# Loading and transposing the tokens in column quarters between the input weight tiles of a hybrid attention, recurrent and expert kernel

### Which function is being tuned?

```python
xn = rms_norm(x, norm_mix[0])
hcat = xn @ w_in                      # 256x1024 @ 1024x704
cq, ckv, k_rope = split(hcat, 384, 256, 64)
q  = rms_norm(cq, g_qa) @ w_qb
kv = rms_norm(ckv, g_kva) @ w_kvb
...                                   # q/k norms, rotary embedding, block-causal attention, @ w_o
x = x + attention                     # then the SwiGLU, the recurrent layer and the experts
```

### Which lines change?

Four transfers of 128 tokens x 512 columns become four of 256 tokens x 256 columns, each with a semaphore of its own. The first goes ahead of everything on SP's list, the others ahead of units 1, 3 and 5. PE transposes quarters 0 and 1 ahead of step 0, quarter 2 after step 1, quarter 3 after step 3. The runs of `warm` go from 6 and 9 to 2, 8 and 4. ACT and DVE take per quarter first its two column blocks, then its two weight units. `norm_squares` and `norm_scale`, which want the whole of `x`, go behind unit 7 on both engines, and on DVE the angle chain goes with them. The transpose of the gain rows moves from behind step 4 to behind step 5 and from PSUM bank 7 to bank 6.

```diff
         def _(sp):
+            def load_x(b):
+
+                at = slice(2 * b * P, 2 * (b + 1) * P)
+                sp.dma_start(res[:, :, at], x[0, :, at].rearrange("(i p) n -> p i n", p=P)).then_inc(x_landed[b], 16)
+
+            load_x(0)
             sp.dma_start(rows[0:R_FFN, :], vectors[0][1]).then_inc(mix_landed, 16)
-            for c in range(2):
-                for i in range(TT):
-                    at = slice(c * BANK, (c + 1) * BANK)
-                    sp.dma_start(res[:, i, at], x[0, i * P:(i + 1) * P, at]).then_inc((x_landed, x2_landed)[c], 16)
             for g, parts in enumerate(units):
+                if g in (1, 3, 5):
+                    load_x((g + 1) // 2)
...
-            warm(6)
-
-            def turn_x():
-
-                for b in range(KD // 2):
-                    pe.wait_ge((x_landed, x2_landed)[b // 2], 16 * TT)
...
-            turn_x()
-            warm(9)
+            warm(2)
...
+            turn_x(0)
+            warm(8)
+            turn_x(1)
+            warm(4)
             pe.wait_ge(cols_ready, 1)
...
-                if k == 4:
-                    pe.wait_ge(act_lo_ready, KD)
+                if k in (1, 3):
+                    turn_x(k // 2 + 2)
+                if k == 5:
                     pe.wait_ge(vec_landed, 16 * (len(vectors) + 1))
...
-            for k in range(4):
-                norm_lo_block(0, R_MIX, k)
-            lo(0)
-            for k in range(4, KD):
+            for k in range(KD):
                 norm_lo_block(0, R_MIX, k)
                 if k % 2:
-                    lo(k // 2 - 1)
-            lo(3)
-            lo(4)
+                    lo(k - 1)
+                    lo(k)
             norm_scale(0)
-            lo(5)
 
             dve.wait_ge(pos_landed, 32)
...
-            lo(6)
-            lo(7)
             dve.wait_ge(rows_turned, 2)
```

More of the change, by code:

```diff
@@ L349, in encoder_trunk @@
         mix_landed = sem("mix_landed")
-        x_landed, vec_landed, small_landed, pos_landed = (
-            sem("x_landed"), sem("vec_landed"), sem("small_landed"), sem("pos_landed"))
+        x_landed = [sem(f"x_landed{b}") for b in range(KD // 2)]
+        vec_landed, small_landed, pos_landed = sem("vec_landed"), sem("small_landed"), sem("pos_landed")
         const_ready = sem("const_ready")
@@ L361, in encoder_trunk @@
         res_ready = sem("res_ready")
-        x2_landed = sem("x2_landed")
         cat_sq = sem("cat_sq")
@@ L713, in _, with turn_x @@
             pe.transpose(ps[:, 0, 0:R_FFN], rows[0:R_FFN, :], ident[0:R_FFN, 0:R_FFN]).then_inc(rows_turned, 1)
-            warm(6)
-            def turn_x():
-                for b in range(KD // 2):
-                    pe.wait_ge((x_landed, x2_landed)[b // 2], 16 * TT)
[L720 to L724, removed]
-            turn_x()
-            warm(9)
+            warm(2)
+            def turn_x(b):
+                pe.wait_ge(x_landed[b], 16)
+                for kk in range(2):
+                    for t in range(TT):
+                        ins = pe.transpose(ps[:, 4 + b, kk * SEQ + t * P:kk * SEQ + (t + 1) * P],
+                                           res[:, t, (2 * b + kk) * P:(2 * b + kk + 1) * P], ident[:])
+                ins.then_inc(xn_turned, 1)
+            turn_x(0)
+            warm(8)
+            turn_x(1)
+            warm(4)
             pe.wait_ge(cols_ready, 1)
@@ L751, in _ @@
                 ins.then_inc(unit_used, 1)
-                if k == 4:
-                    pe.wait_ge(act_lo_ready, KD)
+                if k in (1, 3):
+                    turn_x(k // 2 + 2)
+                if k == 5:
                     pe.wait_ge(vec_landed, 16 * (len(vectors) + 1))
-                    pe.transpose(ps[:, 7, 0:P], rows[:], ident[:])
-                    pe.matmul(ps[:, 7, P:2 * P], ident[:, R_GR:R_GR + 1].to_broadcast([P, P]), rows[:],
+                    pe.transpose(ps[:, 6, 0:P], rows[:], ident[:])
+                    pe.matmul(ps[:, 6, P:2 * P], ident[:, R_GR:R_GR + 1].to_broadcast([P, P]), rows[:],
                               start=True, stop=True).then_inc(rows_turned, 1)
@@ L1328, in norm_squares @@
                 if i == 0:
-                    act.wait_ge(x_landed, 16 * TT)
-                    act.wait_ge(x2_landed, 16 * TT)
+                    for landed in x_landed:
+                        act.wait_ge(landed, 16)
                 else:
@@ L1351, in _ @@
             act.wait_ge(cols_ready, 1)
-            for k in range(4):
-                norm_hi_block(0, R_MIX, k)
-            hi(0)
-            for k in range(4, KD):
+            for k in range(KD):
                 norm_hi_block(0, R_MIX, k)
                 if k % 2:
-                    hi(k // 2 - 1)
-            hi(3)
-            hi(4)
+                    hi(k - 1)
+                    hi(k)
             norm_squares(0)
-            for g in range(5, 9):
-                hi(g)
+            hi(8)
             act.wait_ge(sin_due, 1)
@@ L1787, in norm_scale @@
                 if i == 0:
-                    dve.wait_ge(x_landed, 16 * TT)
-                    dve.wait_ge(x2_landed, 16 * TT)
+                    for landed in x_landed:
+                        dve.wait_ge(landed, 16)
                 else:
@@ L1839, in _ @@
             dve.tensor_scalar(halfr[:], red[:], 0.5, None, ALU.mult).then_inc(sin_due, 1)
-            lo(6)
-            lo(7)
             dve.wait_ge(rows_turned, 2)
-            own.step(dve.tensor_copy(g_rope[:], ps[:, 7, P:2 * P]))
-            dve.tensor_copy(cols[:, R_FFN:P], ps[:, 7, R_FFN:P]).then_inc(cols_ready, 2)
+            own.step(dve.tensor_copy(g_rope[:], ps[:, 6, P:2 * P]))
+            dve.tensor_copy(cols[:, R_FFN:P], ps[:, 6, R_FFN:P]).then_inc(cols_ready, 2)
             lo(8)
```

### Where does the old version spend its time?

One profiled execution on the slowest core, in us unless ns is written; L12 is line 12 of the kernel. 1 busy time (PEld: TensorE's weight loads), 2 busy tenths in 40 slices (PEclk: granted clock), 3 DMA queues, 4 the chain that ended last, 5 costly groups with the idle time before them and its releaser, 6 DMA issues.

```text
span 1351.1 us, 16340 instructions
## 1 busy us (share of the span) xinstructions
PE 1330.8 (98%) x6576; PEld 1123.2 (83%) x6577; DVE 1134.5 (84%) x932; ACT 926.8 (69%) x792; POOL 81.9 (6%) x106
## 2 busy tenths in 40 slices
PE   8999999989999999999999999999999999999997
PEld 7888888879988888888888888888888888888886
DVE  6977766669978888888988888888888888898985
ACT  6875433347757777777777777777777777777774
POOL 5304000000010001000000000000000000000000
PEclk9999999999999999999999999999999999999999
DMA  7569555632689999999999999999999999999970
GB/s 235 175 208 318 189 188 187 187 125 67 233 302 393 376 367 382 377 381 360 385 378 360 379 377 387 347 383 388 364 373 385 377 353 378 391 365 374 382 267 12
DMA packets 145471, 420.71 MB, mean 311 GB/s; under 512 B 8205, under 2 KB 42634, under 8 KB 145392
## 3 DMA queue, kind: packets, MB, share of 16 engines
q1 hardware_dynamic: 141936, 413.17, 83.2%
q0 software_dynamic: 3456, 6.44, 1.7%
HBM read 416.93 MB, written 6.29 MB: 313 GB/s over the span
## 4 chain that ended last, share of the span: by engine, by line
PE 93%; DVE 3%; ACT 2%; issue 1%; DMA 0%; POOL 0%; POOLq 0%; SPq 0%; ACTq 0%; DVEq 0%
PE ps L683 27%; PE ps L685 26%; PE ps L684 26%; PE ps L966 6%; PE ps L971 3%; PE ps L1206 2%; DVE w_lo L1771 1%; ACT w_hi L1701 0%; PE ps L1221 0%; DMA residual<-in_x_dram 0%; DVE w_lo L2344 0%; PE ps L804 0%; PE ps L1159 0%; POOL head_rstd L572 0%; ACT w_hi L1311 0%
## 5 line engine op out<-in xcount | busy, mean ns | idle before, releaser
L2344 DVE TENSOR_TENSOR w_lo<-w_raw,w_hi 128x2048 fp32r<-128x2048 f32 x333 | 759.8, 2291 | 113.8 <-ACT w_hi L1701 111.3
L1701 ACT ACTIVATE w_hi<-w_raw 128x2048 fp32r<-128x2048 f32 x333 | 638.0, 1919 | 237.5 <-PE ps L685 237.5
L683 PE MATMUL ps<-w_hi,expert_in_hi 128*128 128x512 f32 x896 | 353.0, 394 | 0.5 <-DVE w_lo L2344 0.4
L685 PE MATMUL ps<-w_hi,expert_in_lo 128*128 128x512 f32 x896 | 349.3, 390 | 0.0
L684 PE MATMUL ps<-w_lo,expert_in_hi 128*128 128x512 f32 x896 | 349.0, 389 | 0.0
L683 PEld LDWEIGHTS ps<-w_hi,expert_in_hi 128*128 128x128 f32 x896 | 168.3, 188 | 37.8 <-DVE w_lo L2344 3.9
L685 PEld LDWEIGHTS ps<-w_hi,expert_in_lo 128*128 128x128 f32 x896 | 168.2, 188 | 35.7
L684 PEld LDWEIGHTS ps<-w_lo,expert_in_hi 128*128 128x128 f32 x896 | 168.4, 188 | 33.8
L683 PE MATMUL ps<-w_hi,expert_hT_hi 128*128 128x512 f32 x448 | 175.2, 391 | 0.0
L685 PE MATMUL ps<-w_hi,expert_hT_lo 128*128 128x512 f32 x448 | 174.6, 390 | 0.0
L684 PE MATMUL ps<-w_lo,expert_hT_hi 128*128 128x512 f32 x448 | 174.4, 389 | 0.0
(11 more groups left out here) (347 smaller groups left out, 1331.1 us busy)
## 6 DMA issues: line engine op xcount, KB each, us to landing
w_raw<-in_moe_w_dram SPq DMA_DIRECT2D x336, 1024.0 KB, 6.6
w_raw<-in_ffn_w_dram SPq DMA_DIRECT2D x33, 1024.0 KB, 5.4
w_raw<-in_lru_w_in_dram SPq DMA_DIRECT2D x8, 1024.0 KB, 5.7
w_raw<-in_mla_w_o_dram SPq DMA_DIRECT2D x4, 1024.0 KB, 5.0
w_raw<-in_lru_w_out_dram SPq DMA_DIRECT2D x4, 1024.0 KB, 5.2
w_raw<-in_mla_w_in_dram SPq DMA_DIRECT2D x8, 352.0 KB, 7.4
w_raw<-in_mla_w_qb_dram SPq DMA_DIRECT2D x4, 576.0 KB, 4.0
w_raw<-in_mla_w_kvb_dram SPq DMA_DIRECT2D x2, 1024.0 KB, 12.1
```

Of the source, the lines that this page charges most:

```text
L683: pe.matmul(dst, a[0], b[0], start=start, stop=False)
L685: return pe.matmul(dst, a[1], b[0], start=False, stop=stop)
L1701: act.activation(w_hi[hi_slot(N_PRE + u)][:], raw[slot][:], ACT.Copy).then_inc(hi_ready, 1)
L2344: dve.tensor_tensor(w_lo[s][:], raw[s][:], w_hi[h][:].bitcast(F32), ALU.subtract).then_inc(lo_ready, 1)
```

### What were the times without the change?

| what | us |
|---|---|
| median of 3 runs (1353.82 to 1354.41) | 1354.22 |
| the profiled execution | 1352.93 |
| its span, first to last instruction | 1351.1 |
| PE busy in the span | 1330.8 (98%) |
| DVE busy | 1134.5 (84%) |
| ACT busy | 926.8 (69%) |
| POOL busy | 81.9 (6%) |

### What was predicted before the run?

The prediction took PE to bound the kernel, with DVE late at the hcat copy after the change. DVE's lateness of 0.65, raised to 2.56 by the memset's stall, gave +2.6 on 1354.22, so 1356.8, range 1354.5 to 1358.6.

### Did it help?

| | before | after |
|---|---|---|
| median of 22 runs each | 1353.59 | 1356.11 |
| lowest and highest | 1352.44, 1356.04 | 1354.92, 1356.93 |
| the profiled execution | 1352.93 | 1355.08 |
| its span | 1351.1 | 1353.3 |

The account below looks back on a forecast made before the run.

Parts of the forecast that it names:

- Part 1: Kernel start, first loads and transposes of x: step 0 would start at 8.5, 2.6 us earlier than 11.12.
- Part 2: PE from step 0 to step 7: step 7 at 23.2, a gain of 1.7 us if only PE counted.
- The clock at the start: PE's rise to full rate at the start: ahead of step 0, loss taken as 0, range 0 to 1.2 us.
- Part 3: DVE's work up to the hcat copy: without a stall, the copy starts at 26.85, 0.65 us later than before.
- Part 4: DVE's angle chain: POOL's memset of qrT stalls it, so DVE is free at 28.76, 2.56 us later than 26.20.
- the clock falls in PE's new wait: PE's wait for the hcat copy: clock drops, costing 1.3 us more, +3.9 in all, 1358.1; chance 0.12.

Follow-up runs that it names:

- e9: e5 plus 18 identity transposes in PE's wait ahead of the last dense feed-forward product; 1352.06, 0.9984 of before.
- e1: The changed kernel with POOL's memset of qrT moved ahead of its first norm, out of the angle chain's way; 1356.08, 1.0014 of before.
- e6: The changed kernel with one added DVE wait on its own last angle instruction, the one the memset stops; 1358.11, 1.0027 of before.
- e2: The changed kernel with the sums of squares put behind unit 3 and DVE's angle chain behind unit 5, in DVE's idle gaps; 1353.38, 0.9996 of before.
- e10: The kernel before with only 18 identity transposes in PE's wait ahead of the last dense feed-forward product; 1353.56, 0.9996 of before.
- e4: The kernel before with DVE's sum of squares done two more times, so that DVE is late; 1355.26, 1.001 of before.
- e5: e2 plus 3 identity transposes ahead of the transposes of hcat and 13 ahead of the w_kvb products; 1353.39, 0.9992 of before.
- e8: e2 with all quarters of x loaded ahead of the weight units; 1355.87, 1.0009 of before.
- e3: The changed kernel with 24 identity transposes in PE's wait for the hcat copy and 14 ahead of the first w_kvb product; 1353.90, 0.9999 of before.
- e7: The kernel before with 3 identity transposes ahead of the transposes of hcat and 13 ahead of the w_kvb products; 1353.34, 0.9993 of before.

### Why was the prediction right, and where it wasn't?

It said 1356.8 and +2.6; the medians give 1356.11 and +2.5. It said that DVE would be late and PE would wait, and that holds. But of its 2.6 us only the smaller part, 0.65, has the cause that it gave. The larger part, the stall, cost nothing, and the fallen clock and a later quarter 3, which it had at nothing, came to nearly the same sum. That the number fits is luck.

- **Part 1, step 0 at 8.5.** 8.63. The gain row let PE start at 3.81, not at about 3.4.
- **Part 2, PE's path to step 7.** Its rates hold, but PE wasn't the late one, so the gain of 1.7 stayed unused. e9 got 1.5 of it by the medians, 0.9 by the profiles.
- **The clock at the start, taken as 0 of 0 to 1.2.** The full rate came near 9.9, neither at 7.2 nor at 10.8. From 8.63 to 9.89 four matmuls took 1.26 us instead of some 0.7, so 0.5 to 0.6 was lost. Quarter 3 came at 17.35 instead of 16.7: 0.13 from the start, the rest from this. In the profile of e1 the full rate came near 8.75, so this term differs by some 0.5 us between executions of the same instructions; in e6's quarter 1's transposes come every 0.12 us from 7.16 on, as the prediction took it, and in e2's the rate rose only at 10.3. The column of the granted clock reads 1.00 up to 12 us in the profiles of before and after. That PE ran at half rate there is read from the spacing of its matmuls alone, and no row shows that it is the same thing as the falls near 30 us.
- **Part 3, DVE's path.** Idle 2.13 and 1.79 us (said: 2.5 and 1.9). The squares ended at 22.40 (21.83), and the copy came at 27.33. Without a stall part 3 said 26.85: the whole difference is the late quarter. The squares ended 0.57 late and the copy came 0.48 late, so the sum of DVE's work behind them was right within 0.1 us.
- **Part 4, the memset's stall, +1.91 on top: the step that failed.** Place and length were right (L1834 caught, 1.78 us, L524 at 0.19), the consequence was wrong. The prediction took it that "DVE is free at 28.76". The instructions behind the stopped one started regardless and DVE came to the copy at 27.33, and e1 (no stall, no gain) and e6 (a wait behind it, +2.0 us) show that it is worth nothing without a wait. The sum had carried over from before that the copies start 0.30 us behind the memset's end, but there it was L1839's wait for L1838 that held them. That `lo(8)` isn't stopped by a memset, which the Trainium skill states (SBUF — State Buffer, section on SBUF's two separate sides) and for which the prediction kept bounds of 0 and 1.8, shows here: it ran from 25.13 beside the memset until 26.36 and took 2.28 us, as without it.
- **The rival "the clock falls in PE's new wait"** had a chance of 0.12 and was put on top of the stall. It happened, already with a wait of 2.53 us instead of 4.8. The argument against it, that no fall followed the wait of 1.47, overlooked that this one now had another just ahead of it. PE's rate right behind the new wait, the rival's own sign, was still full (28.05 to 29.15); the fall came at the end of the second wait, at 30.3. Its size, 1.3, is near the 1.0 of the profiled execution; over the runs it is more.

What the sum should have been, for the profiled execution: 1.13 for the late copy and about 0.9 for the clock (DVE's group of three splits of the latents starts at 35.02, before at 32.97: 2.05 later, of which 1.13 is the copy). That makes 2.05, measured 2.15. The medians say some 0.4 more; by their mean clocks most runs of after lose more to the clock than the one profiled. The prediction's +2.6 was 0.65 + 1.91.

In the views of the profile, the step could have been seen in the earlier trace rows: the long L1838 is followed by a start only after its end, L1839, and L1839 reads what L1838 writes. Nothing behind L1834 on DVE in the changed kernel does.

### What carries over to other kernels?

When a long stalled instruction stands in a timeline, look at when the next ones *start* and whether one reads its result, before its length goes into a sum. Work that gets moved behind the last input of a chain is paid at the end of that chain as far as the engine has no time to spare there, while the gaps that waiting for that input leaves in the list are nearly free: some 3.5 us of squares and angles (1.15 and 2.35) cost 1.45 us more behind the last unit than in the gaps. And a new wait of PE can cost twice, here 1.13 us by its length and about 0.9 by the clock behind it; transposes of the identity in the wait took the second part away.

### What was unexpected of the hardware?

- **Issue behind a stopped DVE instruction.** With L1834 stopped for 1.78 us by the memset, the next instructions started 0.11, 0.31 and 0.49 us after it, and `lo(8)` kept its 2.28 us. The two copies are listed until 26.43, the time at which L1834 ends, and ACT's sine, which needs L1834's result, started at 26.46.
- **Falls of the clock to the 1.2 GHz level.** After a wait of 2.5 us, 1.1 us of matmuls and a wait of 1.47 us it was 3.3 us (after) or 6.7 us (e1), after 4.21 and 1.47 us it was 10.1 us (e6). A second place, near 290 us, has a wait of 2.3 us, the same before and after; a fall follows in some executions and not in others, and costs 1.4 to 1.7 us from there to PE's last matmul where it does. Of before's runs in the last group 12 of 27 had a mean clock of 0.997 (median 1354.3), 5 a lower one, and 10 had 0.998 (1353.2); with the 18 transposes there all 11 had 0.998 (e10), yet its median was only 0.3 us lower. What decides whether that second fall comes is open: e1, e4, e5, e6 and e8 had it in their profiles, before, after, e2, e3 and e7 didn't.
- **Transposes hold the clock.** With 24 and 14 identity transposes, 0.11 us each, the clock stayed up through two waits that otherwise brought the fall, and with 18 through the one near 290 us.
